# Hybrid streaming encoder layer: the sample streams' value products with the probabilities as the stationary operand

## What was changed

`norm8` keeps the reciprocal of the row sum and no longer scales. `tp8` waits for the exponential. `pv8` swaps the operands: a stream's 64 probability columns are held, and all 256 value columns (64 in C) are moved; the two streams go to the two halves of the array and alternate, in 6 calls. DVE multiplies the 128 x 256 result with the row's reciprocal and a 0/1 mask of the row's own head in one instruction. A new PE step `rows8` sums the four heads' rows with a 0/1 selection, 32 output rows per pack, into the other half of the bank; DVE multiplies these with the gate into `mi8` and frees the bank. `y8` is gone. `rows8` stands in part 4 of each pack, ahead of `sc8`. Mask and selection are made from the identity at the start of the block by four DVE instructions.

```
@@ packs_of_samples
-            if q == PACKS - 1:
-                parts[4].append(("y8", h))
+            parts[4].append(("rows8", h, q))
@@ PE: turn_m of tile 8, tp8, pv8, rows8
-                                pe.wait_ge(mixed, 4)
+                                pe.wait_ge(o_free, o_use3[("pv8", *PACKED[-1])])
-                            pe.wait_ge(probs_scaled, nth(g, p) + 1)
+                            pe.wait_ge(probs_ready, nth(g, p) + 1)
-                            for b2 in range(2):
-                                for hp in range(2):
-                                    c0 = 0 if g == C else hp * P
-                                    for k in range(3):
-                                        ...
-                                        m = nc.tensor.matmul(ob[:, (2 * b2 + hp) * 64:(2 * b2 + hp + 1) * 64], v,
-                                                             pt8[0:w, p % 2, k * P + 64 * b2:k * P + 64 * b2 + 64],
-                                                             start=k == 0, stop=k == 2)
+                            n = HD if g == C else GW
+                            for k in range(3):
+                                w = P if k < 2 else NQ
+                                for b2 in range(2):
+                                    v = v_past(g, p, b2, k)[:, 0:n] if k < 2 else v_new[:, p % 2, b2, 0:n]
+                                    m = nc.tensor.matmul(ob[64 * b2:64 * b2 + 64, 0:n],
+                                                         pt8[0:w, p % 2, k * P + 64 * b2:k * P + 64 * b2 + 64], v,
+                                                         start=k == 0, stop=k == 2)
-                        elif st == "y8":
-                            ...
-                            turn(turn_bank(("y8", g)), [ot8[:, 0, :], ot8[:, 1, :]])
+                        elif st == "rows8":
+                            g, p = a
+                            pe.wait_ge(own_ready, nth(g, p) + 1)
+                            nc.tensor.matmul(ob[32 * p:32 * p + 32, GW:2 * GW], row_of[:, :], own8[:, :],
+                                             start=True, stop=True).then_inc(rows_summed, 1)
@@ ACT: the copy of y8 is gone
@@ DVE: norm8, pv8, rows8
-                            dve.tensor_scalar(probs8[:, p % 2, :], probs8[:, p % 2, :], rs3[:, :], None,
-                                              ALU.mult).then_inc(probs_scaled, 1)
-                            for h in range(H):
-                                ...
-                                x = dve.tensor_copy(
-                                    ot8[r:r + 64, h // 2, 32 * p:32 * p + 32].rearrange("p (b n) -> p b n", b=2),
-                                    src[:, :, h // 2, h * NQ:(h + 1) * NQ])
+                            src = (ob[:, 0:HD].unsqueeze(1).to_broadcast([P, H, HD]) if g == C
+                                   else heads(ob[:, 0:GW]))
+                            dve.scalar_tensor_tensor(out=heads(own8[:, :]), in0=src, scalar=rs3[:, :],
+                                                     in1=head_of[:, 0, :].unsqueeze(2).to_broadcast([P, H, HD]),
+                                                     op0=ALU.mult, op1=ALU.mult).then_inc(own_ready, 1)
+                        elif st == "rows8":
+                            g, p = a
+                            dve.wait_ge(rows_summed, nth(g, p) + 1)
+                            r = slice(32 * p, 32 * p + 32)
+                            dve.tensor_tensor(mi8[r, g * GW:(g + 1) * GW], ob[r, GW:2 * GW], gate_held(g)[r],
+                                              ALU.mult).then_inc(o_free, 1)
-                            dve.tensor_tensor(mi8[:, g * GW:(g + 1) * GW], y8[:, :], gate_held(g),
-                                              ALU.mult).then_inc(mixed, 1)
```

More of the change, by code:

```diff
@@ L456, in count_uses @@
             pj[key] = len(pj) + 1
-        if st in ("tlat", "tqk", "tix", "isc", "tq", "tk", "tcum", "tp8", "t_past", "y8"):
+        if st in ("tlat", "tqk", "tix", "isc", "tq", "tk", "tcum", "tp8", "t_past"):
             tb[key] = len(tb) + 1
@@ L667, in build @@
         probs_ready = sem("probs_ready")
-        probs_scaled = sem("probs_scaled")
         pv_done = sem("pv_done")
@@ L683, in build @@
                                                            sem("iq_diag_ready"), sem("wsel_ready"))
-        ot_ready = sem("ot_ready")
+        own_ready, rows_summed = sem("own_ready"), sem("rows_summed")
         out_w, ple_w, gate_w = sem("out_w"), sem("ple_w"), [sem(f"gate_w{i}") for i in range(2)]
@@ L697, in build @@
             dve_step, pool_step, pj_full, pj_free, t_full, t_free, o_full, o_free, s_full, row_max, probs_ready,
-            probs_scaled, pv_done, idx_full, idx_relu, statsp_in, rstdp_out, past_normed, mixed, q_diag_ready,
-            iq_diag_ready, wsel_ready, ot_ready, bias_loaded]
+            pv_done, idx_full, idx_relu, statsp_in, rstdp_out, past_normed, mixed, q_diag_ready,
+            iq_diag_ready, wsel_ready, own_ready, rows_summed, bias_loaded]
         of_second = [w_second, band_loaded] + w_loaded + [
@@ L1682, in build @@
                 squares_now = s3("squares_now", [P, 2, GW])
-                ot8 = s3("ot8", [P, 2, P])
-                y8 = s3("y8", [P, GW])
+                own8 = s3("own8", [P, GW])
+                head_of = s3("head_of", [P, 2, H])
+                row_of = s3("row_of", [P, 2 * NQ])
                 v_new = s3("v_new", [NQ, 2, 2, GW])
@@ L1913, in _ @@
                             pe.wait_ge(t_free, t_use3["tp8", g, p])
-                            for b2 in range(2):
-                                for hp in range(2):
-                                    c0 = 0 if g == C else hp * P
-                                    for k in range(3):
-                                        w = P if k < 2 else NQ
-                                        v = v_past(g, p, b2, k)[:, c0:c0 + P] if k < 2 else v_new[:, p % 2, b2, c0:c0 + P]
-                                        m = nc.tensor.matmul(ob[:, (2 * b2 + hp) * 64:(2 * b2 + hp + 1) * 64], v,
-                                                             pt8[0:w, p % 2, k * P + 64 * b2:k * P + 64 * b2 + 64],
-                                                             start=k == 0, stop=k == 2)
-                            m.then_inc(pv_done, 1)
-                        elif st == "y8":
-                            (g,) = a
-                            pe.wait_ge(ot_ready, (H - 1) * PACKS * (g + 1))
-                            pe.wait_ge(o_free, o_use3["pv8", g, PACKS - 1])
-                            turn(turn_bank(("y8", g)), [ot8[:, 0, :], ot8[:, 1, :]])
+                            n = HD if g == C else GW
[6 more added lines that the diff above has]
+                                                         start=k == 0, stop=k == 2)
+                            m.then_inc(pv_done, 1)
+                        elif st == "rows8":
[3 more added lines that the diff above has]
+                                             start=True, stop=True).then_inc(rows_summed, 1)
                 @block.scalar
@@ L2010, in _ @@
                             x.then_inc(t_free, 1)
[L2011 to L2016, removed]
                             own(t_free)
@@ L2109, in _ @@
                     link(dve.memset(zero_row[:, :], 0.0))
+                    units = ident[:, :].rearrange("p (b h q) -> p b h q", b=2, h=H)
+                    link(dve.tensor_reduce(head_of[:, :, :], units, AX.X, ALU.add))
+                    link(dve.tensor_tensor(head_of[:, 0, :], head_of[:, 0, :], head_of[:, 1, :], ALU.add))
+                    link(dve.tensor_reduce(row_of[:, :].rearrange("p (b q) -> p b q", b=2),
+                                           ident[:, :].rearrange("p (b h q) -> p b q h", b=2, h=H), AX.X, ALU.add))
                     for st, *a in ending:
@@ L2179, in _ @@
                             link(dve.reciprocal(rs3[:, :], sm3[:, p % 2:p % 2 + 1]))
-                            dve.tensor_scalar(probs8[:, p % 2, :], probs8[:, p % 2, :], rs3[:, :], None,
-                                              ALU.mult).then_inc(probs_scaled, 1)
-                            own(probs_scaled)
                         elif st == "pv8":
@@ L2185, in _ @@
                             dve.wait_ge(pv_done, nth(g, p) + 1)
-                            if p == 0 and g:
-                                dve.wait_ge(t_full, t_use3["y8", g - 1])
-                            for h in range(H):
-                                r = 64 * (h % 2)
-                                src = ob[r:r + 64, 0:256].rearrange("p (b c n) -> p b c n", b=2, c=2)
-                                x = dve.tensor_copy(
-                                    ot8[r:r + 64, h // 2, 32 * p:32 * p + 32].rearrange("p (b n) -> p b n", b=2),
-                                    src[:, :, h // 2, h * NQ:(h + 1) * NQ])
[L2194 to L2198, removed]
```

(9 more changed lines are left out.)

## What the kernel has to compute

```
p = softmax(s)                                   # per stream, head, 16 query rows over 272 keys
y = einsum('bhqk,bkhd->bqhd', p, v)              # value product (C: one v for all heads)
mix = concat([y_a*silu(a_g), y_b*silu(b_g), y_c*silu(c_g), y_d*silu(d_g)])
x = x + mix @ w_out
x = x + sigmoid(rms_norm(x, g_ple) @ w_ple_gate) * (p @ w_ple_proj)
```

## The kernel as it stood

| | |
|---|---|
| median of 3 runs (3183.3 to 3194.09) | 3185.67 us |
| the profiled execution | 3182.55 us |
| its span | 3180.8 us |
| PE busy | 2683.0 us, 84% |
| PE weight loads busy | 1587.3 us, 50% |
| DVE busy | 1618.7 us, 51% |
| ACT busy | 1094.2 us, 34% |
| mean granted clock | 0.917 |

### Profiler output for the unedited kernel

The page is one execution under the profiler, slowest core; times in us unless marked ns, Lnnn a source line. Parts: engine busy times, 40 slices in busy tenths (PEclk is TensorE's granted clock), DMA queues, the critical chain, the costliest instruction groups (busy, mean ns, idle before and its releaser), DMA issues. The chain is left out here.

```text
span 3180.8 us, 35738 instructions
## 1 busy us (share of the span) xinstructions
PE 2683.0 (84%) x11666; PEld 1587.3 (50%) x11666; DVE 1618.7 (51%) x3518; ACT 1094.2 (34%) x2789; POOL 462.4 (15%) x955
## 2 busy tenths in 40 slices
PE   6788788888888799999867887888888787999998
PEld 3344455555555455555333444555555554555553
DVE  2567477665585222442126675866655852224421
ACT  3334354444533322111133343454445333221111
POOL 1110222210011012110011101222100110121100
PEclk9899999999989898889978999999999898988899
DMA  5001000100100421121040010002001004211210
GB/s 167 3 11 39 25 9 6 60 16 14 44 13 9 185 78 36 52 85 46 20 160 4 11 54 7 9 6 63 12 15 44 13 9 185 78 36 52 85 46 20
DMA packets 106639, 145.26 MB, mean 46 GB/s; under 512 B 27608, under 2 KB 85848, under 8 KB 104152
## 3 DMA queue, kind: packets, MB, share of 16 engines
q1 hardware_dynamic: 106456, 142.99, 13.6%
HBM read 113.81 MB, written 28.23 MB: 45 GB/s over the span
## 5 line engine op out<-in xcount | busy, mean ns | idle before, releaser
L1022 PE MATMUL pj<-w_buf,xn_t 128*128 128x512 f32 (+5 forms) x2880 | 982.1, 495 | 38.1 <-ACT sq L1213 13.5
L1022 PEld LDWEIGHTS pj<-w_buf,xn_t 128*128 128x128 f32 x2880 | 549.8, 196 | 401.7 <-issue 275.8
L1395 DVE MAX8 top<-acc 128x8 f32<-128x512 f32 (+5 forms) x384 | 343.5, 894 | 13.4 <-DVE fl L1482 0.2
L1398 DVE MATCH_REPLACE8 acc<-top,acc 128x512 f32<-128x512 f32 (+5 forms) x384 | 336.2, 875 | 0.0
L1789 PE MATMUL sc<-xn_t,mi_t 128*128 128x512 f32 x576 | 294.8, 661 | 3.5 <-DVE xi L2117 1.8
L1010 PE MATMUL tb<-ident,probs 128*128 128x128 f32 x1104 | 174.2, 283 | 120.3 <-ACT probs L1356 37.0
L1789 PE MATMUL sc<-w_buf,xn_t 128*128 128x512 f32 x576 | 261.2, 600 | 0.0
L1356 ACT ACTIVATE probs<-probs,nmx 128x640 f32<-128x640 f32 (+7 forms) x256 | 193.3, 755 | 144.9 <-DVE nmx L1527 122.9
L1181 ACT ACTIVATE z<-pj 128x512 f32<-128x512 f32 (+2 forms) x180 | 74.2, 412 | 418.1 <-PE pj L1022 218.6
L1044 PE MATMUL sc<-kt,qt 64*128 64x512 f32 (+7 forms) x768 | 208.3, 558 | 10.3 <-ACT kt L1181 10.3
L1010 PEld LDWEIGHTS tb<-ident,probs 128*128 128x128 f32 x1104 | 124.0, 142 | 182.0 <-issue 108.7
(11 more groups left out here) (264 smaller groups left out, 3056.2 us busy)
## 6 DMA issues: line engine op xcount, KB each, us to landing
w_buf<-in_w_in SPq DMA_DIRECT2D x18, 1024.0 KB, 8.4
out_xs<-xi SPq DMA_DIRECT2D x18, 512.0 KB, 2.9
mix_scratch<-mixt SPq DMA_DIRECT2D x64, 128.0 KB, 1.8
xn_t<-in_w_out SPq DMA_DIRECT2D x2, 4096.0 KB, 13.5
mi<-mix_scratch SPq DMA_DIRECT2D x16, 512.0 KB, 4.3
ct<-in_a_past SPq DMA_DIRECT2D x8, 1024.0 KB, 5.8
w_buf<-in_w_gate SPq DMA_DIRECT2D x4, 2048.0 KB, 13.4
ct<-in_d_past SPq DMA_DIRECT2D x8, 1024.0 KB, 4.8
```

The lines of the kernel that those rows point to most:

```text
L1022: m = nc.tensor.matmul(pj[:, 0:n], xn_t[:, k, t * P:(t + 1) * P], w[:, k, col:col + n], start=k == 0, stop=k == KC - 1)
L1395: link(dve.max(top8[:, :], x))
L1398: link(dve.match_replace(x, top8[:, :], x, TAKEN))
```

## A guess before measuring

PE was taken to bound the last blocks. The terms summed to 34.3 us a layer, 68.6 in two, from the profiled 3182.55 to 3114, or 3117 as a median; range 3092 to 3150 (the forecast's own 3100 to 3135).

## Measured

The kernel now needs 2.5% less time.

| | before | changed |
|---|---|---|
| median of 4 runs, us | 3184.49 (3182.06 to 3194.09) | 3106.0 (3102.18 to 3111.89) |
| ratio, 95% interval | | 0.9748 (0.9733 to 0.9762) |
| profiled execution, its span, us | 3182.55, 3180.8 | 3102.18, 3100.4 |
| last block of layer 1, of layer 2, us | 499.0, 499.0 | 458.9, 458.2 |
| clock lost in them, us | 48.1, 48.1 | 26.3, 26.1 |

The medians are 78.5 us apart; 68.6 had been forecast. The two profiled executions are 80.4 us apart, and the last blocks hold it all: 40.1 and 40.8.

The account below looks back on a forecast made before the run.

Parts of the forecast that it names:

- (a) to (c): Each pack's PE steps, per layer: faster `pv8` +39.0 us, added `rows8` -6.9, going in and out of 64-column form -6.4.
- Side by side: In `pv8`, the array's two halves run at once; rival that they don't: 20 us a layer left, 3146, chance 0.08.
- (c): Around `pv8` and `rows8`: drains going in and out of the 64-column form, -6.4 us a layer, bounds 0 and -10.
- (d): `y8` goes: transposes leave the stream, +0.9, and the chain from last `pv8` to `turn_m` shortens, +1.1; +2.0 us a layer.
- (e): New PE waits, mainly `rows8` waiting for DVE's masked product: -9.1 us a layer.
- A0: Pack in group A: `rows8` follows `pv8` at once while DVE is still busy, -1.1 us.
- B1: Pack in group B: `pv8` ends earlier, but the next PE step needs B's keys from DVE, -1.8 us.
- C0 to C2: Packs in group C: `rows8` waits because DVE's masked product stands behind `select8`; -1.7, -0.8 and -4.2 us.
- (f): Two packs whose `pv8` runs at half clock: the new ones lose less there, +2.7 us a layer.
- (g): Clock falls behind `pv8`, blamed on long stretches of 64-column instructions, mostly go: +13 us a layer, a tenth taken off.
- A's four equal `pv8` show no fall: Argument in group A for the rival that the clock gains nothing: `pv8` alone isn't what lowers the clock.
- The rival that the clock gains nothing: Clock falls in the last blocks move elsewhere or come of idling alone: 19.3 us a layer, 3147, chance 0.12.

## Review

### Why the prediction came out as it did

- (a) to (c), forecast 25.7 us a layer, measured 27.0: 12 packs x (3.69 - 2.24) + 4 x (3.69 - 1.29). The split was off in each: the old `pv8` takes 3.69 rather than 3.60, the new one 1.59 rather than 1.37 (its 16-row piece runs at 145 ns an instruction, the full rows at 126, `sc8` had shown 114), `rows8` 0.55 rather than 0.43, and what is seen of the ways in and out beside them is 0.1 rather than 0.4. That the new pack came to 2.24 against a forecast of 2.20 is errors that cancelled. Side by side is shown. The old 150 ns were put down to the loading of 128 columns of weights: without changes of the row form the same instruction takes 105 to 110 ns, whether by its weights or not, and the rest went with the changes, which (c) named and thought small. The earlier trace rows stopped short of it; the rows of the old `pv8` above have 180 ns for the 16-row instructions.
- (d) 2.0: last `pv8` to `turn_m` took 6.4 us and takes 3023.69 to 3027.60 = 3.9, as forecast.
- (e) -9.1: A0 1.04 (1.1), B1 1.73 (1.8), C0 to C2 1.70, 0.82, 4.20 (1.7, 0.8, 4.2), with 0.5 hidden: -9.0. Counting DVE's queue and PE's queue from the rows to where they meet gave each wait to 0.1 us, because each side's durations stayed nearly as they were. What the count left out is `isc8` of C1, which waited 0.66 us and now waits 1.20: the loads behind `pv8`, put at nothing, are the next thing to come late.
- (f) and (g), 2.7 + 13 = 15.7, was the term that was mis-sized: the clock gave 21.8 and 22.0 us. The fall at the end of D3 went as well (2.6 us), C3 lost 1.8 instead of 5.0, and the tenth taken off wasn't due. Its direction was right, its reason not, so that the term came near is luck in part. "A's four equal `pv8` show no fall" counted A3 too, which already ran at half clock.
- Sum: 27.0 + 2.0 - 9.0 + 22.0 = 42.0 a layer; the second block gained 40.8. The clock lost counts idle time too, so a sum with it needn't close.

The rival that the clock gains nothing fell with the trace. Idling does go ahead of a fall: behind C2's 4.2 us the clock is 0.50. The Trainium skill, TensorE: Matmul & The Clock Gate, section "HAM oscillation", ties falls to such gaps, and there the trace agrees; but most of the falls before came while PE was busy throughout.

### What to carry to other kernels

Read the starts, not the durations, of short matmuls, and compare a mixed row of them with a plain one of the same form in the same trace: here the old `pv8` had 16-row instructions of 180 ns between 128-row ones of 122 to 148, and that was where the time went. Keep calls of different row counts apart or paired: making the 16-row pieces full ones took 73 us off the two last blocks, and 48 of them were clock. When a new step ties a busy engine to a second one, count both queues up to where they meet; the place of the second engine's instruction within its queue can be worth more than the place of the step that waits for it. And when PE gets faster, ask what the loads behind it then hold up.

### What the runs showed of the hardware that was not expected

- A change between calls of 128 and 16 rows cost 0.13 to 0.14 us: 24 instructions with 128 held and 64 moved columns took 3.69 us with eight of them, 3.18 with four and 2.63 with none.
- The granted clock fell to 1.2 GHz behind stretches in which PE was busy throughout, when these mixed 16-row and 128-row calls with 64 moved columns (48 us lost a block). Behind stretches as long of 64-column instructions of full rows (28 us lost) or of 256-column ones in two column halves (23 to 26) it mostly stayed at 2.4 GHz.
- More rows per instruction were faster: 128-row pieces in the place of the 16-row ones took 72 us (2.2%) off the whole.
